# A two-phase transformer layer: hand-written orders where the mixer changes phase, a reordered steady step, two weights loaded by casting DMAs

## The chip, the cores and the metric

The kernel runs on the 8 cores of one Trainium2 chip. Each core takes one half (4096 tokens) of one of four sequences, and nothing is exchanged between cores. The metric is the device time, in microseconds, of the slowest core. In the rows PE is TensorE, PEld its weight loads, DVE VectorE, ACT ScalarE, POOL GpSimd, and SP the engine that issues most DMAs; L333 is line 333 of the kernel before.

## What is computed

```python
h = rmsnorm(x, norm_pre_mix)
aq, ak, av, mq, mk, mv, mo, mi, mf, gates = split(h @ w_in)
attn_out = sliding_window_attention(rope(aq), rope(ak), av, sinks)     # window 128
mq, mk = split(silu(causal_conv4(concat(mq, mk))))
cell = head_rmsnorm(mlstm_chunkwise(mq, mk, mv, mi, mf))               # chunks of 128
merged = sigmoid(g_attn) * (attn_out @ w_attn_branch) \
       + sigmoid(g_mlstm) * ((sigmoid(mo) * cell) @ w_mlstm_branch)
x = x + rmsnorm(merged @ w_out, norm_post_mix)
x = x + rmsnorm((silu(rmsnorm(x) @ w_gate) * (rmsnorm(x) @ w_up)) @ w_ffn_out)
```

Model width 1024, 8 query heads and 2 key heads of 64, 4 mLSTM heads, FFN width 2816.

## The kernel before

The mLSTM state runs along the sequence. So the mixer first goes over the preceding half (or zeros, for a first half) only to build that state, in 16 light tiles of 256 tokens, and then over its own half in 16 full tiles. After the mixer comes the FFN, which the change doesn't touch.

The mixer is a software pipeline over steps `s` from -2 to 33; each engine has its own program with its own order of calls (`pe_mix`, `act_mix`, `dve_mix`, `pool_mix`, `sp_mix`), written out by hand, with semaphores between them. The number in a call counts chunks of 128 tokens: step `s` handles the chunks `2*s`, `2*s+1` of one tile and prepares tile `t = s+2` in the light half (`u = s+1` in the full one). NP is 16, NT 32.

- In the first half, steps -2 to 15 run one loop. A steady step: TensorE transposes the normalised input (`turn_h`), projects gates (`proj_kvg`) and the mLSTM key channels (`proj_mqk` 2 and 3), projects values (`MV`), spreads per-chunk maxima over partitions (`spread`, L399, a product of `sel` and `Rm`), multiplies keys and weighted values into the state (`state_in`, L415) and does the cumulative sum of the log forget gates (`cumsum`, `turn_ab`).
- VectorE: normalises the input (`head`, L1082), convolves (`conv`, L1172 and L1174), takes the running maximum (`running_max`), fills `Rm` (`to_spread`, L1152 to L1155), finishes the SiLU (`silu`), updates the state (`state`, L1195).
- ScalarE: squares the input (`square_x`), empties PSUM (`evict_h`, `evict_mv`, `evict_kt`), takes `decay`, `log_f`, `tanh_c`, `exp_w`.
- GpSimd: `rstd_x`, `weigh_v` (L1493), `keep`, and `cast`: weights come as float32 by DMA into four staging buffers and are scaled and written as bfloat16 by GpSimd, two pieces a step. There are 44 such pieces; the last 16 are `w_ab` (4), `w_mb` (4) and `w_o` (8), each 128x1024 elements, and `load_at` leaves 8 of them to step 16. SP loads piece `j+4` when `cast(j)` is done.
- Step 14 prepares the first full tile too (flag `main`: queries, all four `proj_mqk`), step 15 prepares none, and step 16 is the first step of the second loop, without the branch and output work that belongs to earlier full tiles. In a full step the cell's output goes `cell_num` (TensorE), `square_n` (ScalarE), `cell_floor` (VectorE, L1262 and L1263), `cell_scale` (GpSimd, L1546 and L1552), `cell_out` (VectorE, L1273), `turn_mo` (TensorE, L447).

PSUM has 8 banks; six are handed out in a ring in TensorE's order (`take`), and a bank's next user waits until its last one is emptied.

## Time and profile before

| | |
|---|---|
| time, median of 3 runs | 2124.82 us (2124.65 to 2125.85) |
| profiled execution | 2126.77 us, span of its slowest core (7) 2125.2 us |
| spans of the 8 cores | 2118.9 to 2125.2 us |
| TensorE busy (core 7) | 1975.7 us, 93% |
| VectorE, GpSimd, ScalarE busy | 1005.7, 888.7, 838.2 us |
| steps 1 to 12 of the mixer | 70.34 to 237.22 us from the start of the span |
| steps 14, 15, 16 | 249.66 to 338.42 us |

Busy time is the time in which an engine has an instruction running, so it does not by itself say what sets the end. The time between the profiled execution and its span lies outside the recorded instructions. Times of steps are counted from one `turn_h` of TensorE to the next one of the same kind, or between the named instructions.

### The profile page before, as it was taken

The page shows a single profiled execution, that of the slowest core. Times are in us where ns is not written, and L with a number is a line of the kernel's source. Part 1 is how long each engine was busy: PE and PEld are TensorE (multiplying, and loading weights), DVE is VectorE, ACT ScalarE, POOL GpSimd, SP SyncE. Part 2 cuts the span into 40 slices and gives each one's busy share as a digit, 9 for nine tenths or more (in the row PEclk, how much of TensorE's full clock was granted, in tenths as well). Part 3 has the DMA queues.
Part 4 walks back from the last instruction along what each step waited for, and adds up shares of the span by engine and source line. Part 5 has one row for each costly group of instructions (what it writes and reads, how often), then busy time and mean ns, then how long its engine had stood idle before and what let it go on. Part 6 is the DMA issues. An engine that isn't in the chain of part 4 may idle for free.

```text
span 2125.2 us, 44446 instructions; the slowest of 8 cores (2118.9 to 2125.2 us)
## 1 busy us (share of the span) xinstructions
PE 1975.7 (93%) x13505; PEld 1141.3 (54%) x13505; DVE 1005.7 (47%) x2552; ACT 838.2 (39%) x1906; POOL 888.7 (42%) x1278
## 2 busy tenths in 40 slices
PE   2787858999999999999999999999999999999998
PEld 1444535666666666666666544444444444444443
DVE  3777766776777767767774221212121222222121
ACT  3677644555555555555554221213122222212111
POOL 2777776666666666666555202020211102020202
PEclk7788878999999999999999999999999999999999
DMA  7545342444444443431221682011121202030201
GB/s 207 152 157 156 114 133 53 81 88 89 84 90 76 91 93 93 93 93 41 73 61 51 207 250 99 21 68 52 50 70 35 85 15 97 9 109 11 80 1 60
DMA packets 102149, 185.23 MB, mean 87 GB/s; under 512 B 8864, under 2 KB 59424, under 8 KB 101792
## 3 DMA queue, kind: packets, MB, share of 16 engines
q1 hardware_dynamic: 76048, 165.09, 24.6%
q0 software_dynamic: 25872, 17.30, 6.6%
q8 instruction: 118, 1.93, 0.4%
q14 instruction: 111, 0.91, 0.1%
HBM read 166.11 MB, written 50.86 MB: 102 GB/s over the span
## 4 chain that ended last, share of the span: by engine, by line
PE 79%; DVE 8%; issue 5%; POOL 3%; ACT 2%; DMA 1%; DVEq 1%; SPq 1%; POOLq 0%; ACTq 0%
PE PS L333 29%; PE PS L1854 29%; PE PS L1897 14%; DVE cacc L1174 2%; PE PS L346 1%; POOL nsc L1546 1%; PE PS L469 1%; DVE cacc L1172 1%; ACT hT L833 1%; PE PS L491 1%; POOL T2g L1552 1%; DMA mergedT<-w_in 1%; PE PS L500 1%; DVE Cst L1195 1%; ACT junkn L915 1%
## 5 line engine op out<-in xcount | busy, mean ns | idle before, releaser
L333 PE MATMUL PS<-hT,arena 128*128 128x256 bf16 (+1 forms) x2816 | 343.2, 276 | 0.6 <-DVE arena L1070 0.5
L1961 DVE TENSOR_TENSOR f_actT<-f_sg,PS 128x512 bf16<-128x512 bf16 x176 | 120.8, 687 | 441.0 <-PE PS L1854 395.7
L333 PE MATMUL PS<-arena,hT 128*128 128x512 bf16 (+2 forms) x1536 | 311.8, 348 | 6.9 <-ACT hT L833 4.4
L1854 PE MATMUL PS<-hT,arena 128*128 128x512 bf16 x1408 | 307.2, 377 | 0.0
L1854 PE MATMUL PS<-f_h2T,arena 128*128 128x512 bf16 x1408 | 306.5, 379 | 0.0
L1897 PE MATMUL PS<-arena,f_actT 128*128 128x512 bf16 x1408 | 305.2, 379 | 0.0
L333 PEld LDWEIGHTS PS<-hT,arena 128*128 128x128 bf16 x2816 | 272.0, 99 | 55.5 <-issue 14.1
L1925 ACT ACTIVATE f_sg<-PS 128x512 bf16<-128x512 f32 x176 | 104.2, 596 | 347.8 <-PE PS L1854 346.8
L1897 PEld LDWEIGHTS PS<-arena,f_actT 128*128 128x128 bf16 x1408 | 137.8, 98 | 166.1
L1854 PEld LDWEIGHTS PS<-f_h2T,arena 128*128 128x128 bf16 x1408 | 137.3, 98 | 163.3
L1854 PEld LDWEIGHTS PS<-hT,arena 128*128 128x128 bf16 x1408 | 134.2, 96 | 165.2
L333 PEld LDWEIGHTS PS<-arena,hT 128*128 128x128 bf16 x1536 | 138.4, 104 | 131.1 <-issue 38.1
L1972 DVE SCALAR_TENSOR_TENSOR f_r<-PS,f_yst,f_gains 128x512 f32<-128x512 f32 x64 | 45.1, 747 | 283.3 <-POOL f_yst L1829 283.3
L1821 POOL TENSOR_SCALAR f_hst<-f_hst 128x1 f32<-128x1 f32 x28 | 5.3, 190 | 384.7 <-ACT f_h L1908 384.7
L1827 POOL TENSOR_TENSOR f_yst<-f_yst 128x1 f32<-128x1 f32 x32 | 6.2, 193 | 359.2 <-ACT f_h L1940 359.2
L1174 DVE SCALAR_TENSOR_TENSOR cacc<-PS,convw_s,cacc 128x256 f32<-128x256 f32 x288 | 139.3, 484 | 31.1 <-DVE cacc L1174 0.5
L1940 ACT ACTIVATE f_h<-PS 128x512 bf16<-128x512 f32 x64 | 38.2, 597 | 275.3 <-PE PS L1897 275.3
L866 ACT ACTIVATE arena<-PS 128x512 bf16<-128x512 f32 x128 | 76.4, 597 | 176.6 <-PE PS L333 175.7
L333 PE MATMUL PS<-arena 128*128 128x256 bf16 x1024 | 132.9, 273 | 0.0
L1562 POOL TENSOR_TENSOR mergedT<-prb 128x256 bf16<-128x256 f32 x128 | 93.9, 738 | 74.1 <-DVE prb L1284 73.9
L333 PE MATMUL PS<-arena,mergedT 128*128 128x512 bf16 x512 | 115.6, 379 | 3.1 <-POOL mergedT L1562 3.1
L1284 DVE SCALAR_TENSOR_TENSOR prb<-arena,PS 128x512 f32<-128x512 bf16 x128 | 87.3, 684 | 59.3 <-PE PS L333 53.6
(170 smaller groups left out, 2879.7 us busy)
## 6 DMA issues: line engine op xcount, KB each, us to landing
arena<-w_bf SPq DMA_DIRECT2D x33, 512.0 KB, 9.4
xb<-xp SPq DMA_DIRECT2D x32, 512.0 KB, 3.9
xb<-xm SPq DMA_DIRECT2D x32, 512.0 KB, 4.7
xr<-xm SPq DMA_DIRECT2D x32, 512.0 KB, 6.8
out<-xr SPq DMA_DIRECT2D x32, 512.0 KB, 5.6
f_xr<-out SPq DMA_DIRECT2D x32, 512.0 KB, 4.1
out<-f_xr SPq DMA_DIRECT2D x32, 512.0 KB, 2.7
f_xh<-out SPq DMA_DIRECT2D x28, 512.0 KB, 6.4
```

The costliest lines, as they stand in the source:

```text
L333: ins = e.matmul(out_ap, lhsT=l, rhs=r, start=(i == 0), stop=(i == n - 1))
L346: ins = e.transpose(B[:, k * 128:(k + 1) * 128], h_sb[g % 2][:, k * 128:(k + 1) * 128], idb[:])
L866: e.activation(out=tg[i % 2][:], in_=P[:, 0:2 * T1], func=AF.Tanh, scale=0.5).then_inc(f, 1)
L1174: ins = STT(out=y, in0=P[:, 1 + j:1 + j + T1], scalar=convw[:, m, j:j + 1], in1=y, op0=ALU.mult, op1=ALU.add)
L1284: STT(out=pr[i % 2], in0=tg[i % 2][:], scalar=1.0, in1=P[:, :], op0=ALU.add, op1=ALU.mult).then_inc(f, 1)
L1562: TT(out=mergedT[:, ob, :], in0=pr[i % 2][:, 0:T1], in1=pr[i % 2][:, T1:2 * T1], op=ALU.add).then_inc(mg_done, 1)
L1854: ins = e.matmul(RING[u % NR], lhsT=l, rhs=r, start=(i == 0), stop=(i == n - 1))
L1897: ins = e.matmul(RING[u % NR], lhsT=actT[:, jb, c * 128:(c + 1) * 128], rhs=Wfo[:, jb, nh * 512:(nh + 1) * 512], start=(jb == 0), stop=(jb ...
L1925: e.activation(out=sg[jb % 2][:], in_=RING[u % NR], func=AF.Silu).then_inc(rfree[u % NR], 1)
L1940: e.activation(out=h2[:, nh * 512:(nh + 1) * 512], in_=RING[u % NR], func=AF.Square, accum_out=yst[:, g % 8, nh:nh + 1]).then_inc(yssq, 1)
L1961: e.tensor_tensor(out=actT[:, jb, :], in0=sg[jb % 2][:], in1=RING[u % NR], op=ALU.mult).then_inc(rfree[u % NR], 1)
L1972: e.scalar_tensor_tensor(out=r2[nh], in0=RING[u % NR], scalar=yst[:, g % 8, 3:4], in1=gains2[:, 1, nh * 512:(nh + 1) * 512], op0=ALU.mult, ...
```

## The change

Four `w_ab` and eight `w_o` pieces no longer go through staging and `cast`: GpSimd issues a DMA that reads float32 and writes bfloat16 into the weights directly (`load_direct`), one in each of steps 0 to 11. That leaves 32 staged pieces, two a step from -2 to 13. The factor 0.5 of `w_ab` moves into `hng`, the variance in `rstd_o` and `gpost` (one extra multiplication of 128x1024 elements at the first `scale_out`). The shared loop now ends at step 13, with a new order on ScalarE, VectorE and GpSimd (on TensorE `turn_mk(2*s+1)` goes ahead of `proj_kvg(2*t)`), and steps 14, 15 and 16 have orders of their own on every engine. No other instruction is added or removed. The diff, cut to its core (indentation shortened; conditions on `main` and on `s == NP - 1` are never true in the shortened loop):

```diff
   for k0 in range(0, 8, g):
     later.append((Wi[:, :, a:b], w_in_v[:, k0:k0 + g, W_COL[a]:W_COL[a] + b - a], k0, g, b - a, "in"))
   w_end[a] = (w_cp, len(later))
-for (name, dst, src, nk) in (("ab", Wab, w_ab, 4), ("mb", Wmb, w_mb, 4), ("o", Wo, w_o, 8)):
+w_mb_v = w_mb.rearrange("(kc p) n -> p kc n", p=128)
+for kc in range(4):
+  later.append((Wmb[:], w_mb_v[:, kc:kc + 1, :], kc, 1, D, "mb"))
+w_end["mb"] = (w_cp, len(later))
+direct = []
+for (name, dst, src, nk) in (("ab", Wab, w_ab, 4), ("o", Wo, w_o, 8)):
   sv = src.rearrange("(kc p) n -> p kc n", p=128)
   for kc in range(nk):
-    later.append((dst[:], sv[:, kc:kc + 1, :], kc, 1, D, name))
-  w_end[name] = (w_cp, len(later))
+    direct.append((name, dst[:, kc:kc + 1, :], sv[:, kc:kc + 1, :]))
+  w_end[name] = (w_dir[name], 16 * nk)
 NF, NL = len(first), len(later)

 load_at = {}
 left = NL
 for s in range(-2, NP):
-  k = min(left - 8, 2)
+  k = min(left, 2)
   load_at[s] = (NL - left, NL - left + k)
   left -= k
-load_at[NP] = (NL - left, NL)
+assert left == 0

 def stage(i, g, w):
   return stg[i % NSTG][:, 0:g * w].rearrange("p (a b) -> p a b", a=g)
...

   def branches(t, ob):
     if ob == 0:
+      weights("ab")
       weights("mb")
       gone(("aoT", 2 * t + 1))
       gone(("moT", 2 * t + 1))
...
...
+  for s in range(NP - 2, NP - 1):
+    t = s + 2
+    turn_h(2 * t)
+    turn_h(2 * t + 1)
+    turn_mk(2 * s)
+    state_in(2 * s - 1)
+    proj_kvg(2 * t)
+    turn_mk(2 * s + 1)
+    proj_kvg(2 * t + 1)
+    proj_tok("q", 2 * t, C_AQ)
+    proj_mqk(t, 0)
+    proj_tok("q", 2 * t + 1, C_AQ)
+    proj_mqk(t, 1)
+    turn_qk(2 * t)
+    proj_tok("MV", 2 * s, C_MV)
+    proj_mqk(t, 2)
+    proj_tok("MV", 2 * s + 1, C_MV)
+    spread(s + 1)
+    proj_mqk(t, 3)
+    state_in(2 * s)
+    cumsum(t)
+    turn_ab(t)
+    turn_qk(2 * t + 1)
+
+  for s in range(NP - 1, NP):
+    t = s + 2
+    turn_mk(2 * s)
+    proj_tok("MV", 2 * s, C_MV)
+    turn_mk(2 * s + 1)
+    state_in(2 * s - 1)
+    proj_tok("MV", 2 * s + 1, C_MV)
+    state_in(2 * s)
+    spread(s + 1)
+    state_in(2 * s + 1)
+
+  for s in range(NP, NP + 1):
+    t, u, v, w = s, s + 1, s - 1, s - 2
+    turn_h(2 * u)
+    scores(2 * t)
+    proj_tok("MV", 2 * t, C_MV)
+    cell_s(2 * t)
+    turn_h(2 * u + 1)
+    turn_neg(2 * t)
+    proj_kvg(2 * u)
+    turn_mk(2 * t)
+    scores_T(2 * t)
+    proj_kvg(2 * u + 1)
+    state_in(2 * t)
+    proj_tok("MO", 2 * t, C_MO)
+    values(2 * t)
+    proj_mqk(u, 0)
+    cell_num(2 * t)
+    proj_tok("q", 2 * u, C_AQ)
+    proj_mqk(u, 1)
+    turn_mo(2 * t)
+    scores(2 * t + 1)
+    turn_qk(2 * u)
+    proj_tok("MV", 2 * t + 1, C_MV)
+    turn_mk(2 * t + 1)
+    turn_ao(2 * t)
+    cell_s(2 * t + 1)
+    turn_neg(2 * t + 1)
+    cumsum(u)
+    scores_T(2 * t + 1)
+    state_in(2 * t + 1)
+    turn_ab(u)
+    cell_num(2 * t + 1)
+    proj_mqk(u, 2)
+    proj_tok("MO", 2 * t + 1, C_MO)
+    values(2 * t + 1)
+    spread(u)
+    proj_tok("q", 2 * u + 1, C_AQ)
+    proj_mqk(u, 3)
+    turn_mo(2 * t + 1)
+    turn_ao(2 * t + 1)
+    turn_qk(2 * u + 1)
+
...
     j0, j1 = load_at[s]
     if 2 * s + 9 <= 2 * NP + 1:
       load_x(2 * s + 9)
-    if j0 < j1:
+    if j0 < j1 and j0 + NSTG < NL:
       load_later(j0 + NSTG)
     if 2 * s + 10 <= 2 * NP + 1:
       load_x(2 * s + 10)
-    for j in range(j0 + 1, j1):
+    for j in range(j0 + 1, min(j1, NL - NSTG)):
       load_later(j + NSTG)
     if s == NP - 3:
...
   e.wait_ge(prep_d, 1)
   square_x(0)
   square_x(1)
-  for s in range(-2, NP):
+  for s in range(-2, NP - 2):
     t = s + 2
     a = t <= NP
     b = s >= 0
     main = t == NP
     nx = s + 3 if s + 3 <= NP else (NP + 1 if s == NP - 1 else None)
+    if nx:
+      square_x(2 * nx)
+    if main:
+      tanh_c(t, 0)
     if a:
       evict_h(2 * t)
       evict_h(2 * t + 1)
...
...
       decay(s + 1)
     if main:
-      tanh_c(t, 0)
+      evict_qk(2 * t)
     if nx:
-      square_x(2 * nx)
+      square_x(2 * nx + 1)
     if a:
       log_f(t)
     if main:
-      evict_qk(2 * t)
+      tanh_c(t, 1)
     if b:
       evict_mv(2 * s)
-    if main:
-      tanh_c(t, 1)
-    if nx:
-      square_x(2 * nx + 1)
     if a:
       tanh_c(t, 2)
-    if b:
-      evict_mv(2 * s + 1)
-    if a:
-      tanh_c(t, 3)
     if s + 1 >= 0:
       exp_w(s + 1)
+    if b:
+      evict_mv(2 * s + 1)
     if t == NP - 1 or main:
       evict_qk(2 * t + 1)
-
...
+  for s in range(NP - 1, NP):
+    t = s + 2
+    nx = s + 3 if s + 3 <= NP else (NP + 1 if s == NP - 1 else None)
+    evict_kt(2 * s)
+    square_x(2 * nx)
+    evict_mv(2 * s)
+    square_x(2 * nx + 1)
+    decay(s + 1)
+    evict_mv(2 * s + 1)
+    evict_kt(2 * s + 1)
+    exp_w(s + 1)
+
+  for s in range(NP, NP + 1):
+    t, u, v, w = s, s + 1, s - 1, s - 2
+    evict_h(2 * u)
+    evict_h(2 * u + 1)
+    evict_mv(2 * t)
+    evict_kt(2 * t)
+    attend(2 * t)
+    log_f(u)
+    square_n(2 * t)
+    square_x(2 * s + 4)
+    tanh_o(2 * t)
+    evict4("moT", 2 * t, mlT)
+    tanh_c(u, 0)
+    evict_qk(2 * u)
+    square_x(2 * s + 5)
+    evict4("aoT", 2 * t, aoT)
+    evict_mv(2 * t + 1)
+    evict_kt(2 * t + 1)
+    tanh_c(u, 1)
+    attend(2 * t + 1)
+    square_n(2 * t + 1)
+    decay(u)
+    tanh_o(2 * t + 1)
+    exp_w(u)
+    evict4("moT", 2 * t + 1, mlT)
+    tanh_c(u, 2)
+    evict4("aoT", 2 * t + 1, aoT)
+    evict_qk(2 * u + 1)
+    tanh_c(u, 3)
+
...
     e.wait_ge(o_rs, m + 1)
     if not m:
       e.wait_ge(gp_in, 16)
+      after(TS(out=gpost[:], in0=gpost[:], scalar1=0.5, scalar2=None, op0=ALU.mult))
     if ropes[0]:
       e.wait_ge(q_add, ropes[0])
...
   head(0)
   head(1)
   load_first()
-  for s in range(-2, NP):
+  for s in range(-2, NP - 2):
     t = s + 2
     a = t <= NP
     b = s >= 0
     main = t == NP
     nx = s + 3 if s + 3 <= NP else (NP + 1 if s == NP - 1 else None)
-    if a:
-      kvg(2 * t)
+    if s + 1 >= 0:
+      to_spread(s + 1)
     if s > 0:
       state(2 * s - 1)
-    if s + 1 >= 0:
-      to_spread(s + 1)
+    if a:
+      kvg(2 * t)
+    if main:
+      conv(t, 0)
+      rope_q(2 * t)
     if a:
       kvg(2 * t + 1)
     if main:
-      rope_q(2 * t)
-      conv(t, 0)
-      rope_q(2 * t + 1)
       silu(t, 0)
       conv(t, 1)
+      rope_q(2 * t + 1)
     if a:
       conv(t, 2)
+    if nx:
+      head(2 * nx)
     if s + 1 >= 0:
       log_w(s + 1)
-    if nx:
-      head(2 * nx)
     if a and not main:
       conv(t, 3)
     if a:
       alpha(t)
-    if main:
-      silu(t, 1)
-      conv(t, 3)
     if nx:
       head(2 * nx + 1)
-    if a:
-      silu(t, 2)
     if b:
       state(2 * s)
+    if main:
+      conv(t, 3)
+      silu(t, 1)
     if s == NP - 1:
       state(2 * s + 1)
     if a:
+      silu(t, 2)
+      running_max(t)
       silu(t, 3)
-      running_max(t)
-
-  for s in range(NP, NT + 2):
...
+  for s in range(NP - 2, NP - 1):
+    t = s + 2
+    kvg(2 * t)
+    kvg(2 * t + 1)
+    to_spread(s + 1)
+    state(2 * s - 1)
+    rope_q(2 * t)
+    conv(t, 0)
+    rope_q(2 * t + 1)
+    silu(t, 0)
+    conv(t, 1)
+    conv(t, 2)
+    silu(t, 1)
+    log_w(s + 1)
+    alpha(t)
+    conv(t, 3)
+    silu(t, 2)
+    silu(t, 3)
+    state(2 * s)
+    running_max(t)
+
+  for s in range(NP - 1, NP):
+    t = s + 2
+    nx = s + 3 if s + 3 <= NP else (NP + 1 if s == NP - 1 else None)
+    to_spread(s + 1)
+    state(2 * s - 1)
+    head(2 * nx)
+    head(2 * nx + 1)
+    log_w(s + 1)
+    state(2 * s)
+    state(2 * s + 1)
+
+  for s in range(NP, NP + 1):
+    t, u, v, w = s, s + 1, s - 1, s - 2
+    row_max(2 * t)
+    spread_max(2 * t)
+    causal(2 * t)
+    kvg(2 * u)
+    kvg(2 * u + 1)
+    norm(2 * t)
+    state(2 * t)
+    conv(u, 0)
+    cell_floor(2 * t)
+    head(2 * s + 4)
+    rope_q(2 * u)
+    cell_out(2 * t)
+    conv(u, 1)
+    row_max(2 * t + 1)
+    causal(2 * t + 1)
+    spread_max(2 * t + 1)
+    silu(u, 0)
+    alpha(u)
+    silu(u, 1)
+    state(2 * t + 1)
+    running_max(u)
+    to_spread(u)
+    conv(u, 2)
+    cell_floor(2 * t + 1)
+    norm(2 * t + 1)
+    rope_q(2 * u + 1)
+    cell_out(2 * t + 1)
+    head(2 * s + 5)
+    log_w(u)
+    conv(u, 3)
+    silu(u, 2)
+    silu(u, 3)
+
...
   def gone(unit):
     b, u = at[unit]
     e.wait_ge(free[b], u + 1)
+
+  def load_direct(i):
+    name, dst, src = direct[i]
+    e.dma_start(out=dst, in_=src).then_inc(w_dir[name], 16)

   def cast(j):
     dst, src, k0, g, w, name = later[j]
...
       k = k0 + q
       if name == "in":
         ins = TS(out=dst[:, k, :], in0=v[:, q, :], scalar1=gpre[:, k:k + 1], scalar2=None, op0=ALU.mult)
-      elif name == "mb":
+      else:
         ins = TS(out=dst[:, k, :], in0=v[:, q, :], scalar1=hng[:, k:k + 1], scalar2=None, op0=ALU.mult)
-      else:
-        ins = TS(out=dst[:, k, :], in0=v[:, q, :], scalar1=0.5 if name == "ab" else 1.0, scalar2=None, op0=ALU.mult)
     ins.then_inc(w_cp, 1)

   def rstd_x(g):
...
     r = ost[:, m % 2, :]
     e.wait_ge(o_ssq, 2 * (m + 1))
     after(TT(out=r[:, 2:3], in0=r[:, 0:1], in1=r[:, 1:2], op=ALU.add))
-    after(TS(out=r[:, 2:3], in0=r[:, 2:3], scalar1=1.0 / D, scalar2=EPS, op0=ALU.mult, op1=ALU.add))
+    after(TS(out=r[:, 2:3], in0=r[:, 2:3], scalar1=0.25 / D, scalar2=EPS, op0=ALU.mult, op1=ALU.add))
     TT(out=r[:, 3:4], in0=r[:, 2:3], in1=nhalf[:, 0:1], op=ALU.pow).then_inc(o_rs, 1)

   def residual(g):
...
   after(e.memset(vb[:, :, :, 64:66], 1.0))
   e.wait_ge(const_in, ALL_CONST)
   e.tensor_copy(out=vb[:, (2 * NP - 1) % 6, :, 64:65], in_=bc(flag[:, 0:1], 1, 2))
-  TS(out=hng[:], in0=hng[:], scalar1=0.25 * 128.0 ** 0.5, scalar2=None, op0=ALU.mult).then_inc(prep_p, 1)
+  TS(out=hng[:], in0=hng[:], scalar1=0.5 * 128.0 ** 0.5, scalar2=None, op0=ALU.mult).then_inc(prep_p, 1)
   e.wait_ge(prep_p, 1)
   rstd_x(0)
   rstd_x(1)
-  for s in range(-2, NP):
+  for s in range(-2, NP - 2):
...
     j0, j1 = load_at[s]
     if main:
-      add_k(2 * t)
       add_q(2 * t)
-      add_k(2 * t + 1)
     if nx:
       rstd_x(2 * nx)
+    if main:
+      add_k(2 * t)
     if j0 < j1:
       cast(j0)
+    if main:
+      add_k(2 * t + 1)
+    if t == NP - 1:
+      add_k(2 * t + 1)
     if b:
       weigh_v(2 * s)
     if nx:
       rstd_x(2 * nx + 1)
     if a:
       keep(t + 1)
-    if t == NP - 1:
-      add_k(2 * t + 1)
+    if 0 <= s < 12:
+      load_direct(s)
     if b:
       weigh_v(2 * s + 1)
     for j in range(j0 + 1, j1):
       cast(j)
     if main:
       add_q(2 * t + 1)
+
+  for s in range(NP - 2, NP - 1):
+    t = s + 2
+    add_k(2 * t)
+    add_q(2 * t)
+    weigh_v(2 * s)
+    add_q(2 * t + 1)
+    keep(t + 1)
+    weigh_v(2 * s + 1)
+    add_k(2 * t + 1)
+
+  for s in range(NP - 1, NP):
+    t = s + 2
+    nx = s + 3 if s + 3 <= NP else (NP + 1 if s == NP - 1 else None)
+    rstd_x(2 * nx)
+    weigh_v(2 * s)
+    rstd_x(2 * nx + 1)
+    weigh_v(2 * s + 1)
   floor_w(NP)

-  for s in range(NP, NT + 2):
+  for s in range(NP, NP + 1):
+    t, u, v, w = s, s + 1, s - 1, s - 2
+    carry(2 * t)
+    weigh_v(2 * t)
+    band(2 * t)
+    rstd_x(2 * s + 4)
+    cell_scale(2 * t)
+    carry(2 * t + 1)
+    add_k(2 * u)
+    keep(u + 1)
+    add_q(2 * u)
+    rstd_x(2 * s + 5)
+    weigh_v(2 * t + 1)
+    band(2 * t + 1)
+    cell_scale(2 * t + 1)
+    add_k(2 * u + 1)
+    add_q(2 * u + 1)
+    floor_w(u)
+
...
       band(2 * t)
     if o:
       residual(2 * w)
-    if s == NP:
-      for j in range(load_at[s][0], load_at[s][0] + 4):
-        cast(j)
-    if o:
       rstd_o(2 * w + 1)
     if s + 2 < NT + 2:
       rstd_x(2 * s + 4)
...
       merge_add(v, 6)
     if a:
       floor_w(u)
-    if s == NP:
-      for j in range(load_at[s][0] + 4, load_at[s][1]):
-        cast(j)
     if c:
       merge_add(v, 7)
```

## Rows read from the trace of the kernel before

**Rows 1.** Windows view: busy us (instructions) by engine, granted clock, DMA share, GB/s.

```profile
70.34:237.22 166.88, 130.91 (x1060) 77.48 (x1057) 128.78 (x410) 117.62 (x217) 126.95 (x137) 0.86 0.49 154
...
168.97:182.62 13.65, 10.72 (x92) 6.39 (x89) 10.74 (x36) 9.77 (x19) 10.43 (x11) 0.87 0.51 155
...
237.22:249.66 12.44, 9.87 (x92) 6.44 (x90) 10.80 (x40) 10.01 (x20) 10.90 (x11) 1.00 0.29 87
...
249.66:275.27 25.61, 19.00 (x131) 12.34 (x132) 20.30 (x68) 9.45 (x19) 15.03 (x11) 0.83 0.22 66
...
275.27:285.56 10.29, 6.95 (x36) 3.05 (x35) 4.38 (x13) 4.74 (x12) 6.91 (x8) 0.75 0.44 155
...
285.56:338.42 52.86, 32.10 (x256) 18.76 (x254) 34.50 (x100) 20.99 (x58) 36.42 (x42) 0.81 0.33 105
```

**Rows 2.** Timeline of PE, one steady step: start, us, line, tiles, count, idle before.

```profile
174.72 0.59 PE L399 MATMUL PS<-Rm,sel_s 128*128 128x20 f32 x2 [1.46 <-DVE Rm L1155]
...
175.14 3.30 PE L333 MATMUL PS<-arena,hT 128*128 128x512 bf16 x8
...
178.28 1.06 PE L333 MATMUL PS<-hT,arena 128*128 128x260 bf16 x8
...
181.23 0.39 PE L385 MATMUL PS<-lfp,trif_s 128*128 128x8 f32 x2
```

**Rows 3.** Timeline of PE in step 13.

```profile
242.53 0.37 PE L399 MATMUL PS<-Rm,sel_s 128*128 128x20 f32 x2 [0.29 <-DVE Rm L1155]
...
242.75 1.89 PE L333 MATMUL PS<-arena,hT 128*128 128x512 bf16 x8
```

**Rows 4.** Timeline of DVE in the same steady step as rows 2.

```profile
168.29 0.75 DVE L1082 TENSOR_SCALAR arena<-xb,xrs 128x1024 bf16<-128x1024 f32 x1
...
177.06 1.19 DVE L1082 TENSOR_SCALAR arena<-xb,xrs 128x1024 bf16<-128x1024 f32 x1
...
179.52 0.54 DVE L1172 TENSOR_SCALAR cacc<-PS,convw_s,convb_s 128x256 f32<-128x256 f32 x1 [1.27 <-PE PS L333]
...
180.17 1.66 DVE L1174 SCALAR_TENSOR_TENSOR cacc<-PS,convw_s,cacc 128x256 f32<-128x256 f32 x3
```

**Rows 5.** Timeline of POOL in the same steady step.

```profile
174.58 0.19 POOL L1478 TENSOR_SCALAR xrs<-xst 128x1 f32<-128x1 f32 x1 [1.04 <-ACT arena L825]
...
175.47 3.24 POOL L1466 TENSOR_SCALAR arena<-mergedT,gpre_s 128x512 bf16<-128x512 f32 x2
```

**Rows 6.** Line L1539 alone (casting DMAs issued by POOL): ns min/median/max.

```profile
L1539 POOL DMA_DIRECT2D w_bf<-w_fi x22: 839/863/1039, 362.8 to 745.7; - x22
...
L1539 POOL DMA_DIRECT2D w_bf<-w_fo x11: 667/675/687, 770.0 to 939.4; - x11
```

**Rows 7.** Timeline of PE, steps 15 and 16.

```profile
277.41 0.59 PE L399 MATMUL PS<-Rm,sel_s 128*128 128x20 f32 x2 [1.04 <-DVE Rm L1155]
...
277.83 4.88 PE L333 MATMUL PS<-arena,hT 128*128 128x512 bf16 x16
...
285.32 0.31 PE L415 MATMUL PS<-arena,ktm 128*64 128x129 bf16 x4 [1.71 <-POOL arena L1493]
...
313.79 0.58 PE L447 MATMUL PS<-idb_s,mo_out 128*128 128x128 bf16 x4 [11.25 <-DVE mo_out L1273]
...
337.08 0.58 PE L447 MATMUL PS<-idb_s,mo_out 128*128 128x128 bf16 x4 [4.84 <-DVE mo_out L1273]
```

**Rows 8.** Timeline of POOL, steps 15 and 16.

```profile
279.10 2.85 POOL L1468 TENSOR_SCALAR arena<-xr,hng_s 128x1024 bf16<-128x1024 f32 x1
...
297.98 2.77 POOL L1470 TENSOR_SCALAR arena<-mergedT 128x1024 bf16<-128x1024 f32 x1
...
303.45 5.50 POOL L1470 TENSOR_SCALAR arena<-xr 128x1024 bf16<-128x1024 f32 x2
...
309.91 1.02 POOL L1546 TENSOR_TENSOR nsc<-nsc,nhalf 128x4 f32<-128x4 f32 x1
```

**Rows 9.** Timeline of DVE in step 16.

```profile
304.62 0.16 DVE L1263 SCALAR_TENSOR_TENSOR nsc<-nsc,nst 128x4 f32<-128x4 f32 x1
```

More of the change, by code:

```diff
@@ L576, in pe_mix @@
+                for s in range(NP + 1, NT + 2):
                     a = s + 1 < NT
@@ L974, in act_mix @@
+                for s in range(NP + 1, NT + 2):
                     a = s + 1 < NT
@@ L1361, in dve_mix @@
+                for s in range(NP + 1, NT + 2):
                     a = s + 1 < NT
@@ L1590, in pool_mix @@
                 rstd_x(1)
-                for s in range(-2, NP):
+                for s in range(-2, NP - 2):
                     t = s + 2
```

55 lines of the change are left out of this document (35 added, 20 removed).

## Prediction

> **What bounds the kernel now.** I read the windows view first, cut at the steps, because a busy share over the whole span mixes a mixer that waits with an FFN that doesn't. Steps 1 to 12 take 166.88 us, 13.91 a step; in one of them TensorE is busy 10.72 of 13.65 us and VectorE 10.74, at a mean granted clock of 0.87 [rows 1]. No engine is full, so it is a loop of waits. The timeline shows it: TensorE stands 1.46 us before `spread`, for `Rm` from VectorE; the next product, `MV` of eight 128x512 matmuls, takes 3.30 us where step 13 needs 1.89 for the same eight [rows 2, 3]; and VectorE then stands 1.27 us before the second `conv`, for that very stretch of TensorE [rows 4]. VectorE waits for TensorE and TensorE for VectorE, once each a step. The reader is to see that the rest of VectorE's step is a chain without a hole: 13.65 - 1.27 = 12.38 us, of which 10.74 are busy and the rest the hops between dependent instructions. Step 13 shows that such a step can be shorter: 12.44 us at clock 1.00, with only 0.29 us before `spread`, although it also rotates keys [rows 1, 3].
>
> Steps 14 and 15 take 35.90 us together, VectorE busy 24.68 of them; step 16 takes 52.86, with TensorE busy 32.10, VectorE 34.50 and GpSimd 36.42 [rows 1]. Here the holes are large: 11.25 and 4.84 us before the two `turn_mo`, 1.71 before the last `state_in` of step 15 [rows 7]. GpSimd's timeline names their cause: casts of `w_mb` and `w_o` of 2.8 us each stand ahead of `weigh_v` and of `cell_scale` [rows 8].
>
> **The steady step.** On VectorE `to_spread` goes to the front of the step and `silu(t, 3)` behind `running_max`, so `Rm` is no longer behind a `kvg` that waits for TensorE, nor behind a state update; on ScalarE the first `square_x` goes ahead of `evict_h`, the second away from in front of `tanh_c`. Three short instructions' worth of work and one wait leave the way to `Rm`; by my schedule of the chain it is ready about 1.2 us earlier (bounds 0 and 1.46), which takes away nearly all of the 1.46 [rows 2]. What is late next: `evict_h`, which now comes after a square, gives `proj_kvg` at about the same time as before, and the bank of `MV` needs `state(2*s-1)`, now just behind `to_spread`; both come out within 0.3 us of the new `spread`. From there the chain is `MV`, `proj_mqk(t, 3)`, `conv`, `alpha`. If the clock stays low there as now (3.30), TensorE's side of the loop is 13.65 - 1.46 + 0.3 = 12.5, with a hop 12.6, and VectorE still waits some 0.7 us. If `MV` takes the 1.89 of step 13, VectorE's chain alone decides, at or a little under its 12.38; as some collisions with GpSimd's casts go (a `head` of 1.19 against 0.75 [rows 4]), 11.8 is the lower end. Between these ends I take 12.45, nearer to the low clock, since TensorE still has a sparse stretch between `turn_h` and `spread`. Gain: 12 x (13.91 - 12.45) = 17.5 us; from the ends 15.7 to 25. Steps -2 to 0 wait for first loads and for GpSimd's longest casts and are costed at nothing, step 13 too, as it has no such wait to lose.
>
> **The casting DMAs in these steps.** One issue a step on GpSimd. The nearest rows are the 33 casting DMAs of the second half: 0.68 us (two rows of 128 partitions) and 0.86, at most 1.04 [rows 6]. GpSimd is busy 10.43 us of a steady step [rows 1], so 11.1 to 11.5 with it: under 12.45, but with little left. What is queued behind the issue is `weigh_v(2*s+1)` and through it `state_in` of the next step, and the second `cast`, 3.24 us, behind which the next `rstd_x` stands [rows 5]; GpSimd's idle of 1.04 us before `rstd_x` [rows 5] is the cover. Costed at nothing; without the cover each us more is a us a step. The data is wanted only in steps 17 and 18. Traffic rises from 4 to 5 transfers of 512 KB in a shorter step: DMA share 0.49 x 1.25 x 13.91 / 12.45 = 0.68 [rows 1], and the x tiles are asked for more than half a step ahead. SP loses twelve loads that each waited for a cast, so nothing on its queue becomes later.
>
> The Trainium skill, page "SBUF — State Buffer", section "A bandwidth-pool intuition that's wrong (but worth ruling out)", speaks against this part: GpSimd writes the descriptors of its DMAs through a port that VectorE can hold for a whole instruction, and it gives 620 ns for such a DMA alone and about 3100 overlapped. By that figure, as an estimate, GpSimd's step is 10.43 + 3.1 = 13.5 us and most of the 17.5 us are gone. The 33 issues in the trace, among a busy VectorE, spread no wider than 0.67 to 1.04 us [rows 6]; I go by the rows.
>
> **Steps 14 and 15.** Two terms. First, `spread(16)`, now at 277.41 [rows 7], hangs on `running_max(16)`, the end of VectorE's long list in step 14. VectorE keeps all of that work (20.30 us busy of 25.61 [rows 1]); the new order saves part of its waits and puts `to_spread` ahead of `state`: about 275.5, a gain of 1.9, bounds 0 and 4. Second, what comes after it: to the end of step 15 8.15 us, of which 4.88 are the sixteen `MV` matmuls, 1.71 the wait for `weigh_v(31)` [rows 7], which stands behind a cast of 2.85 [rows 8]. In the new order the `MV` go ahead of `spread`, into the time in which VectorE convolves and takes the maximum and TensorE has nothing else, and the casts are gone; what is left is `weigh_v(31)` after its eviction, and `state_in`: about 1.9 us. Gain 6.2; if the `MV` are not covered, 1.5.
>
> **Step 16.** The cell's variance leaves VectorE at 304.78 [rows 9], and GpSimd begins on it at 309.91 [rows 8]: four casts, 297.98 to 308.95, and an `rstd_x` are in the way. Without the casts 5.0 us go. The new order gains some more ahead of it (`scores` before `MV`, so that the maximum starts while TensorE still projects): 1.9 by my schedule, bounds 0 and 3. What is late next is ScalarE (square, a table, `tanh_o`) and then `cell_scale`: TensorE still waits some 4 us before the first `turn_mo`. In the second half of the step `conv(u, 3)` (0.54 + 1.66 us [rows 4]), `log_w`, a `silu` and a `head` move behind `cell_out(33)`, which ends the wait of 4.84 [rows 7] about 3.3 us earlier; VectorE then runs that tail while TensorE starts step 17, whose first maximum needs TensorE's `MV` and `scores` first. Bounds 1 and 4.8.
>
> **Other edits at nothing.** The extra scaling of `gpost` is one instruction like `head` (0.75 to 1.19 us [rows 4]), in step 18, where TensorE is the full engine; 1.2 us if uncovered. The changed constants cost nothing, and the added wait of `branches` is for data landed long before.
>
> **Sum.** 17.5 + 1.9 + 6.2 + 5.0 + 1.9 + 3.3 = 35.8 us; I take 35, for hops that such a schedule forgets. The span of 2125.2 becomes 2090.2, the profiled execution's 2126.77 becomes 2091.8; the median of the runs lies 1.95 below that execution, so 2090.
>
> **Rivals.**
> 1. The steady step keeps its 13.9 us: the issue has to wait out instructions of VectorE and GpSimd's queue fills, or TensorE's wait moves from `spread` to a PSUM bank. The first takes an issue of 13.91 - 10.43 = 3.5 us, or a little less with its hops. For it: a cast and a `head` already stretch each other (1.19 against 0.75, [rows 4]). Against it: 1.04 us is the longest of 33 issues [rows 6]. Only the change-over gains: 2125 - 18 = 2107. Chance 0.18. It is the page's rule named above that would bring this about.
> 2. The orders of steps 14 to 16 bring new waits and only the removal of the casts counts (5.0, half of 6.2, 1): 17.5 + 9 = 26, so 2099. For it: the clock is 0.75 to 0.83 there [rows 1], and my schedule has hops it can't see. Chance 0.13.
> 3. The denser steady step holds the clock up, as step 13's 1.00 suggests, and the step falls to 11.8: 25 + 18 = 43, with a little in steps 16 and 17, 2080. Chance 0.12.
> 4. Slower: the casting DMA holds GpSimd so long that it sets the step. It decides where 12 x (10.43 + c - 13.91) exceeds the 18 us of the change-over, that is at c = 5.0 us an issue, five times the longest of rows 6; at 6 us the kernel takes 2137. Chance 0.04.
> 5. Nothing moves: the waits before `turn_mo` are refilled by the latencies of the cell and the steady step stays, 2122 to 2128. TensorE's wait of 11.25 with its cause in plain view speaks against it. Chance 0.03.
>
> **How the numbers follow.** The forecast has 0.50, at 2090, by itself 2083 to 2098. A measurement tells about 0.2% (4 us) from no change: faster is the forecast with rivals 1 to 3, 0.93; same 0.03; slower 0.04. The range takes in rivals 1 to 3: 2079 to 2109; outside it lie rivals 4 and 5 and the tails of the others.
>
> **What would show it.** Steady step: `turn_h` to `turn_h` 12.3 to 12.7 us; the wait before `spread` under 0.5; VectorE's wait before the second `conv` under 0.8; GpSimd's casting issue about 0.7 us; a clock of 0.9 or more. Change-over: `state_in(31)` ends about 8 us earlier relative to the start of step 14; no GpSimd instruction over 2 us in steps 14 to 16; the wait before the first `turn_mo` 4 us instead of 11.25. I am wrong if GpSimd is busy without a hole in steps 0 to 11, if `MV` of step 15 doesn't run before `spread`, or if step 17 becomes longer by what step 16 gains.

## The result, and the profile after

The changed kernel takes 2107.28 us (median of 20 runs; before 2125.17, also 20). The ratio is 0.9919, 95% interval 0.9905 to 0.9934: faster by 0.8%, 17 us by the ratio and 17.9 by the medians, about half of the 35 forecast. Some executions of either kernel are disturbed on one half of the chip, so the ratios compare undisturbed ones. The profiled execution takes 2105.51 us, with a span of 2104.0 on its slowest core (6).

The windows view of the changed kernel, cut at its own steps (1 to 12, 13, 14 and 15, 16, 17) on the slowest core, in the columns of [rows 1] (the third number from the end is the granted clock, as a share of the full one):

```profile
68.72:228.74 160.02, 127.45 (x1047) 78.72 (x1057) 130.60 (x409) 119.76 (x217) 136.00 (x149) 0.84 0.64 178
228.74:242.22 13.48, 9.97 (x92) 6.52 (x90) 11.97 (x39) 9.78 (x19) 10.89 (x12) 1.00 0.28 85
242.22:272.72 30.50, 23.98 (x164) 13.71 (x165) 23.81 (x82) 13.93 (x30) 13.64 (x17) 0.88 0.11 31
272.72:316.03 43.31, 31.36 (x251) 18.42 (x254) 30.97 (x92) 19.66 (x55) 18.88 (x31) 0.85 0.09 32
316.03:368.80 52.77, 49.95 (x439) 35.80 (x444) 38.12 (x109) 27.32 (x72) 27.26 (x44) 0.94 0.34 73
```

Against [rows 1]: steps 1 to 12 lost 6.9 us where 17.5 were forecast, 13.34 a step, and their clock did not rise, it fell from 0.86 to 0.84. Step 13 is 1.0 longer. Steps 14 and 15 lost 5.4 us, step 16 9.6 (8.1 and 10.2 forecast). The change-over is nearly as predicted; the steady step is not.

These rows are of one core, and the other seven differ from it. Over all eight cores of the two profiled executions the steady step goes from 13.81 us on the mean (13.66 to 13.91) to 13.52 (13.27 to 13.63), so that steps 1 to 12 gained 3.5 us and not 6.9; their clock goes from 0.86 to 0.83. Step 13 takes 11.95 us on the other seven cores, 0.5 less than before.

The timeline of TensorE in two of the steady steps, one of 12.2 us and one of 13.3 (`spread`, then `MV`, then the last `proj_mqk`; one record of eight is missing from each `MV`):

```profile
89.08 0.37 PE L405 MATMUL PS<-Rm,sel_s 128*128 128x20 f32 x2 [0.66 <-DVE Rm L1297]
89.94 1.67 PE L339 MATMUL PS<-arena,hT 128*128 128x512 bf16 x7 [0.49 <-DVE Cst L1337]
91.44 1.06 PE L339 MATMUL PS<-hT,arena 128*128 128x260 bf16 x8
...
155.29 0.37 PE L405 MATMUL PS<-Rm,sel_s 128*128 128x20 f32 x2 [0.63 <-DVE Rm L1297]
156.32 3.15 PE L339 MATMUL PS<-arena,hT 128*128 128x512 bf16 x7 [0.65 <-DVE gb L1246]
159.30 1.06 PE L339 MATMUL PS<-hT,arena 128*128 128x260 bf16 x8
```

The wait before `spread` did fall, from 1.46 [rows 2] to 0.6, but a wait of 0.5 to 0.65 for a PSUM bank came up behind it. The two steps wait alike; what differs is `MV`, 1.67 us at the full clock (2.4 GHz) or 3.15 at the half one (1.2 GHz). The steps fall into groups: about 12.1 us, about 13.3, and 14.6 to 15.5. Three rows of the windows view, of steps 2, 7 and 3, show that the groups go with the granted clock:

```profile
84.11:96.27 12.16, 9.10 (x91) 5.94 (x89) 10.54 (x35) 10.03 (x19) 11.66 (x15) 1.00 0.47 125
150.31:163.64 13.33, 10.52 (x90) 6.27 (x88) 10.70 (x35) 9.95 (x19) 11.06 (x13) 0.87 0.63 182
96.27:111.74 15.47, 12.75 (x90) 7.56 (x88) 11.74 (x36) 9.89 (x19) 11.50 (x13) 0.67 0.69 207
```

Of the 96 such steps of the eight cores, 31 have the full clock throughout and take 12.1 us on the mean; the other 65 take 14.2.

The groups of VectorE in steps 1 to 12 (count | busy us, mean ns | idle before):

```profile
L1224 DVE TENSOR_SCALAR arena<-xb,xrs 128x1024 bf16<-128x1024 f32 x25 | 28.5, 1140 | 0.0
...
L1314 DVE TENSOR_SCALAR cacc<-PS,convw_s,convb_s 128x256 f32<-128x256 f32 x24 | 12.9, 538 | 10.6 <-PE PS L339 10.6
L1324 DVE SCALAR_TENSOR_TENSOR arena<-ctanh,cacc 128x256 bf16<-128x256 bf16 x24 | 12.9, 536 | 2.2 <-DVE mst L1289 2.2
```

The second `conv` still waits 10.6 us for TensorE (before 17.6). `silu` (L1324) fell from 16.0 us to 12.9. But the same 25 `head`s take 28.5 us instead of 23.0. Where most of that comes from is in the timelines of VectorE, GpSimd and TensorE in one of the long cases:

```profile
95.60 2.26 DVE L1224 TENSOR_SCALAR arena<-xb,xrs 128x1024 bf16<-128x1024 f32 x1
```

```profile
95.48 0.64 POOL L1670 DMA_DIRECT2D arena<-w_ab  x1
96.15 1.06 POOL L1705 TENSOR_TENSOR arena<-arena,ew 128x516 bf16<-128x516 bf16 x1
97.18 3.66 POOL L1680 TENSOR_SCALAR arena<-prb,gpre_s 128x512 bf16<-128x512 f32 x2
```

```profile
98.00 1.01 PE L352 MATMUL PS<-idb_s,arena 128*128 128x128 bf16 x8 [1.00 <-DVE arena L1224]
```

The `head` starts 0.12 us after GpSimd's DMA issue and ends 0.65 us after `weigh_v`. It takes three times its 0.75 [rows 4]; the issue and `weigh_v` keep their usual length. TensorE waits 1.00 us for this `head` and is at the half clock when it goes on (its eight transposes take 1.01 us, at the full clock 0.62). So the issue costs 0.64 us on GpSimd, as forecast, and what it pushes into VectorE's way was costed at nothing.

The change-over, timeline of TensorE, in the columns of [rows 7]:

```profile
269.90 0.40 PE L405 MATMUL PS<-Rm,sel_s 128*128 128x20 f32 x2
272.34 0.43 PE L421 MATMUL PS<-arena,ktm 128*64 128x129 bf16 x4 [2.04 <-POOL arena L1705]
...
293.43 0.58 PE L453 MATMUL PS<-idb_s,mo_out 128*128 128x128 bf16 x4 [4.75 <-DVE mo_out L1415]
...
314.50 0.38 PE L453 MATMUL PS<-idb_s,mo_out 128*128 128x128 bf16 x4 [2.97 <-DVE mo_out L1415]
```

The waits before the two `turn_mo` are 4.75 and 2.97 us instead of 11.25 and 4.84. `spread(16)` comes 27.7 us after the start of step 14, as before (277.41 - 249.66): the 1.9 us forecast there didn't come on this core; on the mean of the eight 0.7 did. What follows it fell from 8.2 us to 2.9 (2.5 on the mean).

### The profile page after: what moved, and what is told of

The parts are those of the page before. It is cut to its first block, busy times and chain, and to the rows that moved or that the text cites. A ratio compares the mean times of both kernels' runs of the same rounds, so it can differ in the third digit from the quotient of the medians.

```text
span 2104.0 us, 44257 instructions; the slowest of 8 cores (2097.7 to 2104.0 us)
## 1 busy us (share of the span) xinstructions
PE 1962.3 (93%) x13349; PEld 1140.7 (54%) x13505; DVE 1007.4 (48%) x2553; ACT 840.2 (40%) x1906; POOL 866.0 (41%) x1278
## 4 chain that ended last, share of the span: by engine, by line
PE 80%; DVE 8%; issue 5%; POOL 3%; ACT 2%; DMA 1%; SPq 1%; DVEq 1%; POOLq 0%; ACTq 0%
PE PS L339 29%; PE PS L2100 29%; PE PS L2143 14%; DVE cacc L1316 2%; PE PS L352 1%; POOL nsc L1758 1%; PE PS L475 1%; ACT hT L915 1%; PE PS L497 1%; DVE cacc L1314 1%; POOL T2g L1764 1%; ACT junkn L997 1%; PE PS L506 1%; DMA mergedT<-w_in 1%; PE PS L493 1%
## 5 line engine op out<-in xcount | busy, mean ns | idle before, releaser
L339 PE MATMUL PS<-hT,arena 128*128 128x256 bf16 (+1 forms) x2816 | 348.4, 278 | 0.0
L339 PE MATMUL PS<-arena,hT 128*128 128x512 bf16 (+2 forms) x1456 | 285.3, 338 | 27.3 <-ACT hT L915 12.0
L339 PEld LDWEIGHTS PS<-arena,hT 128*128 128x128 bf16 x1536 | 132.9, 101 | 138.6 <-issue 43.4
```

The costliest lines, as they stand in the source:

```text
L339: ins = e.matmul(out_ap, lhsT=l, rhs=r, start=(i == 0), stop=(i == n - 1))
```

## The experiments

Two theories stood against each other. Collisions: the DMA issue shifts GpSimd's work into VectorE's `head`. Clock: TensorE's half clock in `MV` holds VectorE up whatever else is gained. Times in this table are means over the eight cores of one profiled execution of each kernel: steps 1 to 12 (one step, in brackets the least and the most of a core) with their granted clock, step 13, steps 14 and 15 to the end of `state_in(31)`, and from there to the first `turn_h` of step 18. Lines of single instructions further down are of the slowest core, where nothing else is said. The ratio is of whole runs, to the kernel before.

| kernel | ratio (95%) | steps 1-12 | clock | 13 | 14+15 | 16+17 |
|---|---|---|---|---|---|---|
| before | 1 | 13.81 (13.66-13.91) | 0.86 | 12.4 | 36.0 | 108.0 |
| changed | 0.9919 (0.9905-0.9934) | 13.52 (13.27-13.63) | 0.83 | 12.1 | 29.5 | 97.9 |
| e1_loads_only | 0.9975 (0.9965-0.9985) | 13.79 (13.65-13.97) | 0.87 | 12.6 | 35.7 | 100.8 |
| e2_old_steady | 0.9936 (0.9923-0.9949) | 13.81 (13.66-13.97) | 0.86 | 12.6 | 31.5 | 97.7 |
| e3_old_change | 0.9964 (0.9951-0.9977) | 13.53 (13.36-13.64) | 0.84 | 11.9 | 35.1 | 102.2 |
| e4_loads_late | 0.9883 (0.9868-0.9897) | 12.81 (12.69-13.19) | 0.93 | 11.9 | 30.2 | 99.0 |
| e5_keys_first | 0.9979 (0.9964-0.9994) | 14.22 (14.16-14.29) | 0.84 | 14.3 | 30.5 | 98.9 |
| e6_padded | 0.9828 (0.9810-0.9846) | 12.15 (12.15-12.16) | 1.00 | 12.5 | 30.1 | 98.3 |
| e7_change_tuned | 0.9866 (0.9845-0.9887) | 12.76 (12.69-12.88) | 0.93 | 11.9 | 30.1 | 98.7 |
| e8_padded_issue | 0.9859 (0.9843-0.9874) | 12.51 (12.51-12.52) | 1.00 | 13.3 | 29.7 | 98.2 |
| e9_old_steady_padded | 0.9940 (0.9927-0.9953) | 13.85 (13.75-14.05) | 0.94 | 13.2 | 29.6 | 97.7 |
| e10_combined | 0.9827 (0.9814-0.9840) | 12.15 (12.15-12.16) | 1.00 | 11.9 | 29.4 | 97.3 |
| e11_tail_ahead | 0.9851 (0.9837-0.9866) | 12.15 (12.15-12.16) | 1.00 | 12.1 | 29.7 | 99.0 |
| e12_before_padded | 0.9968 (0.9956-0.9980) | 13.13 (13.12-13.14) | 1.00 | 13.4 | 35.2 | 108.2 |

### Undoing the change by parts

**e1_loads_only**: the loops of the kernel before, with `load_direct` and without its casts.

```diff
                     keep(t + 1)
+                    if 0 <= s < 12:
+                        load_direct(s)
                     ...
-                    if s == NP:
-                        for j in range(load_at[s][0], load_at[s][0] + 4):
-                            cast(j)
```

> The kernel before with the casting DMAs alone: w_ab and w_o loaded by GpSimd's DMAs in steps 0 to 11, no casts in steps 14 to 16, all orders as before. Theory (collisions: GpSimd's issue pushes its next work into VectorE's second head of the step): the steady steps become longer than the 13.91 us of before, some with a head of 2 us, by 3 to 7 us over the twelve steps, while step 16 loses the 5.0 us of its casts and step 15 the 1.7 of the late weigh_v: about 2121. Rival (the issue is free, only the low clock of TensorE kept the new steady step long): steady steps stay at 13.9, the change-over gains 6.7 or more: 2118 or less.

**e2_old_steady**: in the changed kernel, the bodies of the loops over `range(-2, NP - 2)` are again those of the kernel before, on TensorE, ScalarE, VectorE and GpSimd, with `load_direct` behind `keep`.

> The changed kernel with the old order on all engines in steps -2 to 13; casting DMAs and the new orders of steps 14 to 16 stay. Theory (collisions): the old order meets the issue too, so its steps are 14.2 to 14.5 us and the kernel takes 2107 + 12 x (14.35 - 13.34) = 2119 or so, less the 1.0 us by which step 13 became longer. Rival (the issue is free): steps of 13.9, 2107 + 6.9 - 1.0 = 2113.

**e3_old_change**: the other half; the shared loop's old bodies run steps 14 and 15, the old second loop runs from 16, without casts.

> The changed kernel with the old orders in steps 14 to 16, without casts there; the steady steps as changed. Tells what of the 15.0 us that steps 14 to 16 gained comes from their orders and what from the casts that left. As forecast: casts 5.0 in step 16 and 1.7 in step 15, so 8.3 us slower than the changed kernel: 2115.5. Rival (only the casts counted, the new orders bring waits of their own): 2107 to 2109.

What follows. With the old order the issue cost nothing in the steady steps (13.81 before, 13.79 in e1, 13.81 in e2), against the collision theory's 14.2 or more; e1's time, 2119.9, lies between its two forecasts, and e2 came out below even its rival. The reordering is worth only 0.3 us a step with the issue in place (13.81 to 13.52, and 13.53 in e3, whose steady steps have the changed kernel's code). In the change-over, leaving out the casts gains 0.3 us of steps 14 and 15 and 7.2 of 16 and 17 (before against e1), and the orders 4.1 and 3.1 on top (e1 against e2). The time of e3, over its forecast of 2115.5 by 2 us or so at its ratio, points the same way: without the new orders 5.6 and 4.3 us are missing.

### The issue out of the way

**e4_loads_late**, on the changed kernel:

```diff
-                    if 0 <= s < 12:
-                        load_direct(s)
 ...
                     weigh_v(2 * s + 1)
                     add_k(2 * t + 1)
+                    for i in range(12):
+                        load_direct(i)
```

> The changed kernel with all twelve casting DMAs issued by GpSimd at the end of step 14 instead of one in each of steps 0 to 11. Theory (collisions): without the issue ahead of weigh_v the second head of a steady step stays at 0.75 to 0.8 us, no step takes 15 us, the twelve steps lose 4 to 8 us and the kernel takes 2100 to 2103. Rival (TensorE's low clock alone sets the step): heads shorten, but the steps stay at 13.3 on the mean and the time at 2106 to 2108. A loss of up to 3 us is possible in steps 15 and 16, where the twelve issues (7.7 us) would stand ahead of weigh_v.

The time is as the collision theory has it, and so are the steps: 12.81 us on the mean of the cores, 0.71 less than in the changed kernel, or 8.5 over the twelve (forecast 4 to 8). The rival, steps of 13.3, fell. Only the slowest core of e4, with 13.19, comes near it. VectorE's groups in steps 1 to 12 of that core, and then of core 3, one of the other seven (12.74 us a step):

```profile
L1224 DVE TENSOR_SCALAR arena<-xb,xrs 128x1024 bf16<-128x1024 f32 x25 | 25.2, 1006 | 0.0
...
L1314 DVE TENSOR_SCALAR cacc<-PS,convw_s,convb_s 128x256 f32<-128x256 f32 x24 | 12.9, 537 | 10.8 <-PE PS L339 10.8
```

```profile
L1224 DVE TENSOR_SCALAR arena<-xb,xrs 128x1024 bf16<-128x1024 f32 x25 | 24.6, 982 | 0.0
...
L1314 DVE TENSOR_SCALAR cacc<-PS,convw_s,convb_s 128x256 f32<-128x256 f32 x24 | 12.9, 537 | 7.6 <-PE PS L339 7.6
```

On the slowest cores 3.3 us went out of the `head`s (28.5 to 25.2), and no `head` reaches 2 us any more. The rest of the 8.5 us came with the clock, which rose from 0.83 to 0.93. The steps that have the full clock throughout are as long as in the changed kernel, 12.1 us on the mean; but there are 47 of them among 96 instead of 31, and the others take 13.5 us instead of 14.2. So the collisions are real, and much of their cost comes by way of TensorE's clock. That the longer `head`s are what lets it fall is read from the order of events, as in the step shown above; no run tested it by itself.

### The clock

**e5_keys_first**, on e4: `MV`, slow or not, no longer stands in front of what VectorE waits for.

```diff
                         spread(s + 1)
+                    if a:
+                        proj_mqk(t, 3)
                     if b:
                         proj_tok("MV", 2 * s, C_MV)
-                    if a:
-                        proj_mqk(t, 3)
```

> As e4_loads_late, and in steps -2 to 13 TensorE projects the last channels (proj_mqk 3) ahead of MV of the first chunk instead of behind it. Theory (the steady step is long because MV runs at the low clock and VectorE's second conv waits behind it): VectorE's wait before that conv (10.8 us over steps 1 to 12 in e4) goes, steps of 12.1 to 12.5, the twelve steps lose 8 to 12 us and the kernel takes 2090 to 2094. Rival (VectorE or GpSimd sets the step elsewhere; the clock only fills time that is there): the wait turns up in another place, steps stay at 13.2, 2100 to 2103, or later weigh_v makes it worse.

The wait before `conv` went, and the kernel became 1% slower than e4: 14.22 us a step. TensorE's timeline in one step shows where the wait turned up:

```profile
134.42 1.89 PE L339 MATMUL PS<-hT,arena 128*128 128x260 bf16 x8 [0.38 <-DVE Cst L1337]
136.11 4.46 PE L339 MATMUL PS<-arena,hT 128*128 128x512 bf16 x16
141.16 0.31 PE L421 MATMUL PS<-arena,ktm 128*64 128x129 bf16 x4 [0.59 <-POOL arena L1705]
141.40 0.39 PE L391 MATMUL PS<-lfp,trif_s 128*128 128x8 f32 x2
```

Now `proj_mqk` runs at the half clock, `MV` ends later, and `state_in` waits for its `weigh_v`; behind it on TensorE stands `cumsum`, for which VectorE then waits 25.6 us over the twelve steps. So `MV` has no slack on its other side either. The rival was right.

**e6_padded**, on e4: TensorE fills its waits with matmuls that nobody reads. **e8_padded_issue** is the same edit on the changed kernel (the conditions that keep `pad` to steps 0 to 13 are left out here).

```diff
+                def pad(n):
+                    for i in range(n):
+                        e.matmul(PS[6][:, 0:256], lhsT=idb[:], rhs=Wi[:, i, C_MK:C_MK + 256], start=True, stop=True)
 ...
+                        pad(2)
                         proj_kvg(2 * t)
+                        pad(3)
                         proj_kvg(2 * t + 1)
                         proj_mqk(t, 2)
+                        pad(4)
                         spread(s + 1)
+                        pad(3)
                         proj_tok("MV", 2 * s, C_MV)
 ...
                         cumsum(t)
+                        pad(4)
                         turn_ab(t)
```

> As e4_loads_late, and TensorE runs 16 extra matmuls of 128x256 into an unused bank in each of steps 0 to 13, in its waits before proj_kvg, spread, MV and turn_ab; nothing reads them. Theory (the granted clock is the cause): the clock of steps 1 to 12 rises from 0.90 towards 1.00, MV takes 1.67 us for the seven records in nearly every step instead of 3.1, steps of 12.05 to 12.3, the kernel 2088 to 2093. Rival (the clock stays as it is whatever fills the holes, or VectorE sets the step anyway): the extra 1.6 to 3.2 us of matmuls stand in the way, steps of 13.3 to 14.5, 2103 to 2118.

> The changed kernel (one casting DMA in each of steps 0 to 11) with the extra matmuls of e6. Theory (clock): most of e6's gain is there with the issues in place, steps of 12.2 to 12.6, 2094 to 2097; what is left over e6 is the price of the issues. Rival (GpSimd full, or collisions with its issues, as soon as the step is short): steps no shorter than the 13.3 of the changed kernel, 2105 to 2108.

Windows view of e6, then of e8, steps 1 to 12:

```profile
68.97:214.88 145.91, 130.69 (x1240) 83.23 (x1249) 126.71 (x409) 119.27 (x217) 129.09 (x138) 1.00 0.58 173
```

```profile
68.16:218.41 150.25, 131.03 (x1251) 83.29 (x1249) 131.25 (x409) 119.89 (x217) 135.72 (x149) 1.00 0.80 189
```

And TensorE in one step of e6 (L536 is the padding), which is to be held beside the step of 13.3 us above:

```profile
110.10 0.60 PE L536 MATMUL PS<-arena,idb_s 128*128 128x256 bf16 x4
110.84 0.37 PE L405 MATMUL PS<-Rm,sel_s 128*128 128x20 f32 x2
111.06 0.49 PE L536 MATMUL PS<-arena,idb_s 128*128 128x256 bf16 x3
111.70 1.67 PE L339 MATMUL PS<-arena,hT 128*128 128x512 bf16 x7 [0.15 <-issue]
113.21 1.06 PE L339 MATMUL PS<-hT,arena 128*128 128x260 bf16 x8
```

`MV` still starts 0.86 us after `spread`, as it did without padding (89.08 to 89.94), so there the padding takes only time that was waited. The granted clock is 1.00, the wait before `conv` is gone on every core, and the step takes 12.51 us with the issue and 12.15 without, both as the theory had it. Nothing but the padding differs between the changed kernel and e8: the 12.1 us by which steps 1 to 12 fell (9.8 on the slowest cores) are what the half clock cost. The issue still costs 4.3 us at the full clock, and VectorE's `head`s hold it, in e6 and in e8:

```profile
L1239 DVE TENSOR_SCALAR arena<-xb,xrs 128x1024 bf16<-128x1024 f32 x25 | 26.5, 1062 | 0.0
```

```profile
L1239 DVE TENSOR_SCALAR arena<-xb,xrs 128x1024 bf16<-128x1024 f32 x25 | 31.4, 1257 | 0.0
```

The Trainium skill, page "TensorE: Matmul & The Clock Gate", section "HAM oscillation — how this bites in real kernels", tells of a loop that falls back to the half clock in each of its waits, and advises restructuring the loop or padding M, a dimension of its product. These runs agree in part: the clock falls back here too, to 0.83 on the mean, but the new order did not stop that, and what held it at 1.00 was extra matmuls in the waits, not a larger product.

### Is it the clock alone?

**e9_old_steady_padded** is e2, and **e12_before_padded** the kernel before, each with the same `pad` calls in the same places.

> As e2_old_steady (old order in steps -2 to 13, casting DMAs, new orders of steps 14 to 16) with the 16 extra matmuls of e6 in each of steps 0 to 13. Theory (the clock is what the steady step lacked; the reordering itself takes away a wait that at the full clock is hidden behind VectorE): steps of 12.4 to 12.9 us, 2097 to 2102, within 4 us of e8. Rival (the new order is worth its 0.5 us a step at either clock): 2096.7 + 7 = 2103 to 2105, or more.

> The kernel before, unchanged but for the 16 extra matmuls of e6 in each of steps 0 to 13. Theory (clock): steps 1 to 12 fall from 13.91 to 12.4 or 12.5, without any of the change: 2125 - 17 = 2108. Rival (the old order needs its waits whatever the clock, and the extra matmuls stand in the way): 13.6 to 14.5 a step, 2122 to 2130.

In e12 the clock goes to 1.00 and the step to 13.13 only, not to 12.4: of the 16.8 us by which VectorE's wait before `conv` fell on the slowest core (17.6 to 0.8), `silu` took 4.6 and a new wait for `cumsum` 3.0. In e9 the clock goes from 0.86 to 0.94, and the step is no shorter than without padding (13.85, in e2 13.81). Here the theory fell: the clock alone doesn't make the step. VectorE's groups in steps 1 to 12 of e9:

```profile
L1338 DVE SCALAR_TENSOR_TENSOR arena<-ctanh,cacc 128x256 bf16<-128x256 bf16 x25 | 27.2, 1088 | 0.0
...
L1328 DVE TENSOR_SCALAR cacc<-PS,convw_s,convb_s 128x256 f32<-128x256 f32 x24 | 13.0, 541 | 5.6 <-PE PS L339 5.6
```

The same lines of e2, without padding:

```profile
L1323 DVE SCALAR_TENSOR_TENSOR arena<-ctanh,cacc 128x256 bf16<-128x256 bf16 x25 | 16.4, 654 | 0.0
...
L1313 DVE TENSOR_SCALAR cacc<-PS,convw_s,convb_s 128x256 f32<-128x256 f32 x24 | 12.9, 538 | 17.1 <-PE PS L339 17.1
```

The wait for TensorE fell by 11.5 us, and `silu` took 10.8 of them. The timelines of VectorE and GpSimd in a step of e9 show how:

```profile
124.70 2.23 DVE L1338 SCALAR_TENSOR_TENSOR arena<-ctanh,cacc 128x256 bf16<-128x256 bf16 x1
```

```profile
123.94 0.97 POOL L1684 DMA_DIRECT2D arena<-w_o  x1
124.93 1.06 POOL L1719 TENSOR_TENSOR arena<-arena,ew 128x516 bf16<-128x516 bf16 x1
```

It starts during the issue and ends 0.94 us after `weigh_v`; at its shortest in this kernel it takes 0.41. In the old order `silu` follows the `head` directly and now comes at the time of GpSimd's issue; in e12, without an issue, it grew from 640 ns to 823. In the new order, behind `state` and `running_max`, it takes 490 in e6. So with padding the reordering is worth 1.0 us a step without the issue (13.13 to 12.15) and 1.3 with it (13.85 to 12.51), and for the most part by taking `silu` out of GpSimd's way. Without padding it was 1.0 without the issue (13.81 to 12.81) and 0.3 with it (13.81 to 13.52).

The Trainium skill, page "SBUF — State Buffer", section "Who interferes with whom", states that VectorE and GpSimd share a port pair, that in VectorE's two-port modes one of them holds it for a whole instruction while the other waits, and that a VectorE instruction with two SBUF inputs meets a GpSimd instruction that reads SBUF. The rows agree as far as VectorE's side goes: `head` 2.26 us against 0.75, `silu` 1088 ns against 490. It is VectorE that pays most here; GpSimd's issues take 0.63 to 0.83 us in the changed kernel and 0.97 at most in e9.

### The change-over again

**e7_change_tuned**, on e4: the issues spread over step 14 (3, 6 and 3), `MV` of chunk 30 out of step 15, and there `state_in(29)` ahead of `turn_mk(31)` and

```diff
                     cumsum(t)
-                    turn_ab(t)
+                    proj_tok("MV", 2 * (s + 1), C_MV)
                     turn_qk(2 * t + 1)
+                    turn_ab(t)
 ...
                     evict_mv(2 * s)
-                    square_x(2 * nx + 1)
+                    evict_kt(2 * s + 1)
                     decay(s + 1)
+                    square_x(2 * nx + 1)
```

> As e4_loads_late, with steps 14 and 15 changed: the issues spread over GpSimd's holes in step 14, TensorE projects MV of chunk 30 in its 2.2 us wait before turn_ab instead of behind it, and ScalarE takes decay ahead of the second square. Theory (step 15 is bound by MV at the low clock, then weigh_v(31), and by decay standing behind a square): 2 to 3.5 us less than e4, 2099 to 2100. Rival (VectorE's convolutions and running maximum set the end of step 15, MV lies beside them): within 1 us of e4.

Steps 14 and 15 take 30.1 us, in e4 30.2: the rival was right. On six of the eight cores `spread(16)` now waits 0.8 us for VectorE's maximum, and the last `state_in` then 2.8 for `weigh_v(31)`. What else e7 gained on the slowest core lies in steps 1 to 12, where its orders are those of e4: 12.88 us a step against 13.19. Over the eight cores the same code took 12.76 and 12.81, and the intervals of the two ratios overlap. One core can thus differ by almost 4 us between unpadded kernels with the same code.

**e11_tail_ahead**, on e6:

```diff
-                    rope_q(2 * u + 1)
-                    cell_out(2 * t + 1)
                     head(2 * s + 5)
                     log_w(u)
                     conv(u, 3)
+                    rope_q(2 * u + 1)
+                    cell_out(2 * t + 1)
                     silu(u, 2)
```

> e6_padded with a head, log_w and conv(u, 3) of step 16 on VectorE ahead of the second cell_out again, as in the kernel before. Tests the last term of the prediction, 3.3 us for having them behind it, of which step 17 seems to give 1.0 back: if both are right, step 16 becomes 3.3 us longer and step 17 1.0 shorter, 2094.3. Rival (the tail only moves from one step into the next): no difference from e6 over steps 16 and 17 together.

On the mean of the cores step 16 (to the first `turn_h` of step 17) became 2.2 us longer, 48.8 against 46.6, and step 17 shorter by 1.4, 50.3 against 51.7: 0.7 net. By its ratio e11 is the slower one, but the two intervals overlap. Of the forecast 3.3 us two thirds are there in the step, and most of that returns in the next one.

**e10_combined**: e6 with e7's orders, and `pad` (8, 8, 3 and 12) ahead of `turn_mk(2*s)`, `state_in(2*s-1)`, `MV` and the last `state_in` of step 15.

> e6_padded with the orders of e7 in steps 14 and 15 and extra matmuls in three waits of step 15 as well. Theory (clock): MV of chunks 31 and 32 at 1.9 us instead of 3.2 to 3.3, some of it hidden: 1 to 3 us less than e6, 2089 to 2091. Rival (VectorE's maximum and weigh_v set steps 14 and 15): within 1 us of e6.

Steps 14 and 15 take 29.4 us, 0.6 less than in e6, as the rival has it, and the ratios of e10 and e6 are equal. The `MV` are faster, but `spread(16)` then waits 0.8 us for the maximum and the last `state_in` 1.5 for `weigh_v(31)`. It is the fastest kernel of the study by its median, 2088.35 us, 1.7% under the kernel before.

## Why the prediction was right or wrong

**The steady step** is the step that failed: 17.5 us forecast, 3.5 measured on the mean of the cores (6.9 on the slowest). Two terms were wrong, the low-clock end of the step and the issue at nothing. Without the issue the order gave 12.0 us (13.81 to 12.81 a step, e4), 5.5 less than forecast; the issue then took 8.5 of these.

The low-clock end: the wait for `Rm` fell by 0.8 us, not by 1.2, and the bank for `MV` was not "within 0.3 us" but 0.5 to 0.65 behind `spread`: together 1.1 to 1.3 us of TensorE's loop where the sum had 0.3. So the stated end of 12.5 to 12.6 us was itself wrong: 13.65 - 1.46 + 1.28 = 13.47, and such steps take 13.3. Steps near the 12.45 came only with the full clock, as e8 shows with 12.51, and the clock, expected at 0.9 or more, was 0.83. The remark that TensorE "still has a sparse stretch" was made, and then not paid for.

**The casting DMAs in these steps** were costed at nothing with GpSimd's hole as the cover. The issue has its forecast length (0.64 us, at most 0.83) and GpSimd its hole, so that row was read rightly. But the cover named was that of GpSimd's queue, while the cost arises on VectorE: on the slowest core the `head`s take 5.5 us more than before, 3.3 of them by the issue. Taken out, the issue gives 8.5 us over steps 1 to 12 at the clock there was (e4) and 4.3 at the full clock (e6 against e8); the difference is what it does to the clock. The 13.5 us that the prediction worked out from the Trainium skill's page "SBUF — State Buffer", section "A bandwidth-pool intuition that's wrong (but worth ruling out)", lie near the measured 13.52, by another way: no issue was stretched to that page's 3100 ns, and with it in place 12.51 is possible.

**Step 13**, at nothing, takes 11.95 us on seven cores, 0.5 less than before, and 13.47 on the slowest, 1.0 more. The longer time is not the issue's alone: in e6, without issues, it comes on three of the eight cores. What decides between the two was not tried.

**Steps 14 and 15**: the second term was right in kind, 5.3 us of 6.2 (5.7 on the mean), with a last wait of 2.04 us for `weigh_v(31)` left. The first, `spread(16)` 1.9 us earlier, gave nothing on the slowest core and 0.7 on the mean. That the casts stood in the way of step 15 was wrong too: without them the old order gains 0.3 to 0.9 us (e1, e3).

**Step 16** was right in size (10.2 forecast, 9.6 measured, 10.1 with step 17 on the mean) and not in its parts. The casts were worth 7.2 us over steps 16 and 17 (e1), more than the 5.0 forecast, the orders 3.1 to 4.3, less than the 5.2, since step 17 gives back part of the last term (e11). The first wait, forecast at 4 us, is 4.75. That no GpSimd instruction there would take over 2 us held but for the end of one cast that begins in step 13.

**The rivals.** The first gave the measured time, 2107, and its steady step of 13.9 us is nearer to the measured 13.52 than the forecast is. Its second mechanism, the wait moving from `spread` to a bank, did happen in part; of its first, the issue did cost, but by way of VectorE and the clock and not by a length of 3.5 us. The third named the clock, and that mattered: its 11.8 us a step was too little even with the clock held (12.15 without the issue), and the reordering alone did not hold it.

## What to carry to other kernels

A wait in a loop between two engines is worth its length only if nothing stands up behind it and the clock of the stretch is known: cost such a loop at the half clock unless its waits really close, and try matmuls nobody reads in the waits of a sparse TensorE, which took 12 us out of steps 1 to 12 here where the change had taken 3.5. Price a new instruction on GpSimd on VectorE as well: by what it shifts into a `tensor_scalar`, or into an instruction with two SBUF inputs. Read a stretch on all cores before explaining it: the slowest core of e4 alone, with 13.19 us a step, would have hidden what the issue cost. And take an order over the end of the step: of the 2.2 us that the last term gave in step 16, 1.4 came back in step 17.

## What was not expected of the hardware

Extra work made the kernel faster: 16 more matmuls a step, and steps 1 to 12 fell from 12.81 us each (e4) to 12.15. An instruction of 0.64 us on GpSimd cost 0.71 us a step where GpSimd had idle time for it, and 0.36 once the clock was held. And a faster TensorE can be lost at once elsewhere: in e9 the 11.5 us that `conv` no longer waited went almost wholly into `silu`, from 654 ns to 1088, because the shift in time laid it on GpSimd's instructions.
